# Two transformer blocks on one core: the mixers' work in another order, and the convolution's silu from the hyperbolic tangent

## The diff under test

Seven things change, all of them in the mixers of the first block or for them:

1. In each pair the first turning goes ahead of the next pair's scores, except in the pair after an end (`i - 1 in ends`), where the scores stay first.
2. The last weighing of an end goes ahead of `turn_inverse`, and the first output panel is cut into parts that stand between the last pair's turnings (`LAST_PARTS`).
3. The table `BETWEEN` is new: in layer 0 `pool` 0 goes from pair 7 to pair 4, `pool` 1 from 7 to 6, `wf` 1 from 6 to 7; in layer 1 `pool` 0 goes from 5 to 3, `pool` 1 from the head of pair 6 into it, and the two `pointwise` products come one place later each.
4. `sum` (the squares' sum by matmuls with one column) is cut in two, writes M1 instead of a product's bank, and has a product between its halves; the square root of it (`root`) stands ahead of the next pair's first turning.
5. silu(y) = y/2 (1 + tanh(y/2)): the norm's gain and shift are halved once at the start, VectorE applies them (`tensor_scalar`), ScalarE takes only the tanh, into the free tile of the gated input, and VectorE makes (tanh + 1) times y/2.
6. The split of `wout`'s second weight panel (`high`) moves from the end of the input panels to pair 2 (`weights`).
7. In layer 0 VectorE does ten convolution taps beside pair 0 instead of four, and fewer later.

```diff
-    (4, "a"): [("square",), ("wf", 0, 1)], (4, 0): [("sum", 0)],
+    (4, 0): [("square",), ("wf", 0, 1)],
+    (5, "r"): [("root",)], (5, "a"): [("sum", 0), ("wf", 1, 1), ("sum", 1)], (5, 1): [("spread", 0)],
...
+LAST_PARTS = ((0, 3, 5, 7), (0, 2, 4, 6, 7))
...
                         elif kind == "sum":
-                            claim(step[1])
-                            sum_squares(2, width, LN, out=F[:, 512 * step[1]:512 * step[1] + 8], gap=ACC_AT[1] - NX)
-                            reader[step[1]] = (sd_ready, n["inst"])
+                            _, a = step
+                            if a == 0:
+                                pe.wait_ge(pair_copied, chunk_base(l, i))
+                            n["direct"] += 1
+                            pe.wait_ge(sq_ready, n["direct"])
+                            for tb in range(nb):
+                                t = tb * P + (ACC_AT[1] - NX if tb > 3 else 0)
+                                mm = pe.matmul(M1[:, tb:tb + 1], LN[n["sq"] % 2][:, t:t + P], ones[:, 0:1],
+                                               start=(a == 0 and tb == 0), stop=(a == 1 and tb == nb - 1), skip_group_check=True)
+                            mm.then_inc(sq_used, 1)
...
+                    if c == 0 and (i, "r") in BETWEEN[l]:
+                        pe.wait_ge(sd_ready, n["inst"])
                     wait(pe, pair_copied, at)
...
                     between(i, "a")
-                    if i + 1 < len(pairs):
+                    if i + 1 == len(pairs):
+                        wout(0, *LAST_PARTS[l][0:2])
+                    elif i - 1 in ends:
                         scores(i + 1)
-                    else:
-                        wout(0, 0, 7)
                     for c in range(len(pieces(pairs[i]))):
                         turn_probs(i, c)
+                        if c == 0 and i + 1 < len(pairs) and i - 1 not in ends:
+                            scores(i + 1)
                         if c:
                             weigh(i, c - 1)
                         between(i, c)
+                        if i + 1 == len(pairs):
+                            wout(0, *LAST_PARTS[l][c + 1:c + 3])
+                    weigh(i, c)
                     if i in ends:
                         turn_inverse(i)
-                    weigh(i, c)
...
-                        if j + 2 not in THIRD:
+                        if j + 2 not in THIRD and not (name[:3] == "win" and p == g.n - 1):
                             high(j + 2)
...
+                        elif kind == "root":
+                            root(width, 256, source=M1)
+                        elif kind == "weights":
+                            high(GEMM[f"wout{l}"].j0 + 1)
                         elif kind == "silu":
-                            act.wait_ge(ln_scaled, l + 1)
+                            act.wait_ge(ln_scaled, 2 * l + 2)
                             for a in range(2):
-                                nc.scalar.activation(acc[:, a, 0:wide], acc[:, a, 0:wide], ACT.Silu, scale=pa(f"lng{l}")[:, a:a + 1],
-                                                     bias=pa(f"lnb{l}")[:, a:a + 1]).then_inc(ln_act, 1)
+                                nc.scalar.activation(LN[a][:, 0:wide], acc[:, a, 0:wide], ACT.Tanh).then_inc(ln_tanh, 1)
...
                             for a in range(2):
-                                ins = nc.vector.tensor_tensor(acc[:, a, 0:wide], acc[:, a, 0:wide],
-                                                              F[:, 512 * step[1]:512 * step[1] + wide], ALU.mult)
-                            ins.then_inc(ln_scaled, 1)
+                                nc.vector.tensor_tensor(acc[:, a, 0:wide], acc[:, a, 0:wide],
+                                                        F[:, 512 * step[1]:512 * step[1] + wide], ALU.mult).then_inc(ln_rooted, 1)
+                            for a in range(2):
+                                dve.wait_ge(ln_rooted, 2 * l + a + 1)
+                                nc.vector.tensor_scalar(acc[:, a, 0:wide], acc[:, a, 0:wide], pa(f"lng{l}")[:, a:a + 1],
+                                                        pa(f"lnb{l}")[:, a:a + 1], ALU.mult, ALU.add).then_inc(ln_scaled, 1)
+                        elif kind == "silu":
+                            for a in range(2):
+                                dve.wait_ge(ln_tanh, 2 * l + a + 1)
+                                nc.vector.scalar_tensor_tensor(acc[:, a, 0:wide], LN[a][:, 0:wide], 1.0, acc[:, a, 0:wide],
+                                                               ALU.add, ALU.mult).then_inc(ln_act, 1)
...
-                        conv_taps(((49, 53, 58, 62), (54, 58, 62, 62))[l][i])
+                        conv_taps(((55, 57, 59, 62), (54, 58, 62, 62))[l][i])
```

More of the change, by code:

```diff
@@ L297 @@
     (1, "a"): [("ft", 0), ("ft", 1), ("ft", 2), ("ft", 3)], (1, 0): [("ft", 4)], (1, 1): [("ft", 5)],
-    (2, "a"): [("dft", 0, 0)], (2, 1): [("dft", 0, 1)],
+    (2, "a"): [("dft", 0, 0)], (2, 0): [("weights",)], (2, 1): [("dft", 0, 1)],
     (3, "a"): [("dft", 1, 0)], (3, 1): [("dft", 1, 1)],
-    (4, 1): [("mean", 0)],
-    (5, "a"): [("square",)], (5, 0): [("wf", 0, 0)], (5, 2): [("sum", 0)],
-    (6, "a"): [("wf", 1, 0)], (6, 1): [("spread", 0)],
-    (7, "a"): [("silu",), ("pool", 0, 0)], (7, 1): [("pool", 1, 0)],
+    (4, "a"): [("pool", 0, 0)], (4, 1): [("mean", 0)],
+    (5, 0): [("square",), ("wf", 0, 0)],
+    (6, "r"): [("root",)], (6, "a"): [("sum", 0), ("pool", 1, 0), ("sum", 1)], (6, 1): [("spread", 0)],
+    (7, 1): [("silu",)], (7, 2): [("wf", 1, 0)],
     (8, "a"): [("pointwise", 0, 0)], (8, 1): [("pointwise", 1, 0)],
@@ L307 @@
     (1, "a"): [("ft", 0), ("ft", 1)], (1, 0): [("ft", 2)], (1, 1): [("ft", 3)],
-    (2, "a"): [("dft", 0, 0)], (2, 1): [("dft", 0, 1)],
-    (3, 2): [("mean", 0)],
-    (4, "a"): [("square",), ("wf", 0, 1)], (4, 0): [("sum", 0)],
-    (5, "a"): [("wf", 1, 1)], (5, 0): [("spread", 0)], (5, 1): [("pool", 0, 1)],
-    (6, "a"): [("silu",), ("pool", 1, 1)], (6, 0): [("pointwise", 0, 0)], (6, 1): [("pointwise", 1, 1)],
+    (2, "a"): [("dft", 0, 0)], (2, 0): [("weights",)], (2, 1): [("dft", 0, 1)],
+    (3, 1): [("pool", 0, 1)], (3, 2): [("mean", 0)],
+    (4, 0): [("square",), ("wf", 0, 1)],
+    (5, "r"): [("root",)], (5, "a"): [("sum", 0), ("wf", 1, 1), ("sum", 1)], (5, 1): [("spread", 0)],
+    (6, 0): [("silu",)], (6, 1): [("pool", 1, 1)], (6, 2): [("pointwise", 0, 0)],
+    (7, "a"): [("pointwise", 1, 1)],
 })
+LAST_PARTS = ((0, 3, 5, 7), (0, 2, 4, 6, 7))
 WOUT_ORDER = (0, 2, 3, 4, 5, 6, 7, 1)
@@ L838, in _ @@
                 if j == GEMM["wout0"].j0 + 3:
-                    sp.wait_ge(operand_lo, OPS["mix0"] + mix_order(0)["pool", 1, 0] + 1)
+                    sp.wait_ge(operand_lo, OPS["mix0"] + mix_order(0)["wf", 1, 0] + 1)
                     for own in range(MOD_RING, MOD_RING + 4):
@@ L1239, in between @@
                             mm.then_inc(ln_sum, 1)
-                            reader[0] = reader[1] = (ln_centered, l + 1)
+                            for b in (0, 1)[:2 - l]:
+                                reader[b] = (ln_centered, l + 1)
                         elif kind == "sum":
-                            claim(step[1])
-                            sum_squares(2, width, LN, out=F[:, 512 * step[1]:512 * step[1] + 8], gap=ACC_AT[1] - NX)
-                            reader[step[1]] = (sd_ready, n["inst"])
+                            _, a = step
[8 more added lines that the diff above has]
+                            mm.then_inc(sq_used, 1)
+                            n["sq"] += 1
+                            n["inst"] += a
                         elif kind == "spread":
@@ L1895, in between @@
                             rms([acc[:, a, 0:wide] for a in range(2)], wide, LN, lambda a: None)
-                        elif kind == "sum":
-                            root(width, 256, source=F[:, 512 * step[1]:512 * step[1] + 8])
+                        elif kind == "root":
+                            root(width, 256, source=M1)
+                        elif kind == "weights":
+                            high(GEMM[f"wout{l}"].j0 + 1)
                         elif kind == "silu":
-                            act.wait_ge(ln_scaled, l + 1)
+                            act.wait_ge(ln_scaled, 2 * l + 2)
                             for a in range(2):
-                                nc.scalar.activation(acc[:, a, 0:wide], acc[:, a, 0:wide], ACT.Silu, scale=pa(f"lng{l}")[:, a:a + 1],
-                                                     bias=pa(f"lnb{l}")[:, a:a + 1]).then_inc(ln_act, 1)
+                                nc.scalar.activation(LN[a][:, 0:wide], acc[:, a, 0:wide], ACT.Tanh).then_inc(ln_tanh, 1)
                         elif kind in ("wf", "pointwise", "pool"):
@@ L1942, in mixers @@
                 for i in range(len(pairs)):
+                    between(i, "r")
                     between(i, "a")
@@ L2768, in _ @@
```

(3 more changed lines are left out.)

5 lines of the change are left out of this document (3 added, 2 removed).

## The program it belongs to

```python
def conv_module(a, dw_w, dw_b, ln_g, ln_b, w_pw):
    glu = a[..., :W_CONV] * jax.nn.sigmoid(a[..., W_CONV:])
    y = lax.conv_general_dilated(...) + dw_b            # 31 taps, per channel
    y = jax.nn.silu(layer_norm(y, ln_g, ln_b))
    return y @ w_pw

def mixers_and_ffn(x, p, attn, ...):
    four = fourier_mixer(p[..., OFF_F:OFF_C], w_f)
    conv = conv_module(p[..., OFF_C:OFF_P], dw_w, dw_b, ln_g, ln_b, w_pw)
    pool = pool_mixer(p[..., OFF_P:], w_pl, pl_scale)
    mix = jnp.concatenate([attn, four, conv, pool], axis=-1) @ w_o
    ...
```

## Where the time went without the edit

| | |
|---|---|
| runs | 2178.47 us median, 2173.16 to 2178.79, of three |
| the profiled execution | 2179.04 us; its span in the trace 2177.2 us |
| mean granted clock of TensorE | 0.985 of 2.4 GHz |
| busy share of the span: TensorE, VectorE, ScalarE, GpSimd | 97%, 59%, 39%, 30% |
| mixers of layer 0 | 147.2 to 268.1 us of the span |
| mixers of layer 1 | 960.1 to 1049.4 us of the span |
| HBM read | 207.28 MB, 96 GB/s over the span |

### One profiled run, no edit

One profiled execution on the slowest core, in us unless ns is written; L12 is line 12 of the kernel. 1 busy time (PEld: TensorE's weight loads), 2 busy tenths in 40 slices (PEclk: granted clock), 3 DMA queues, 4 the chain that ended last, 5 costly groups with the idle time before them and its releaser, 6 DMA issues.

```text
span 2177.2 us, 27684 instructions
## 1 busy us (share of the span) xinstructions
PE 2105.4 (97%) x10888; PEld 1752.0 (80%) x10888; DVE 1294.6 (59%) x1801; ACT 845.8 (39%) x1368; POOL 648.8 (30%) x332
## 2 busy tenths in 40 slices
PE   9998899999999999988999999999999999999998
PEld 6885588989999998865778888877788888888757
DVE  5987487777787778888765522256132444442273
ACT  4335426415244254535452222243272222334553
POOL 0010003233222223210444444454234444423302
PEclk9999999999999999999999999999999999989999
DMA  8412241243422424322334232335223333312401
GB/s 322 126 36 82 69 155 40 71 134 99 131 90 86 137 72 145 99 68 88 122 93 148 85 111 83 107 96 145 77 68 90 97 96 98 95 49 62 151 1 58
DMA packets 66784, 216.68 MB, mean 100 GB/s; under 512 B 7904, under 2 KB 12768, under 8 KB 65248
## 3 DMA queue, kind: packets, MB, share of 16 engines
q1 hardware_dynamic: 64208, 208.67, 30.3%
q10 hardware_dynamic: 2448, 6.25, 0.9%
HBM read 207.28 MB, written 2.10 MB: 96 GB/s over the span
## 4 chain that ended last, share of the span: by engine, by line
PE 85%; DVE 7%; ACT 4%; issue 3%; POOL 1%; DMA 0%; DVEq 0%; ACTq 0%
PE prod L936 57%; PE prod L1007 7%; PE misc L1007 5%; PE misc L1026 2%; PE prod L1137 2%; PE prod L1189 1%; PE prod L1280 1%; PE misc L1470 1%; PE misc L1124 1%; PE prod L1101 1%; PE prod L1044 1%; PE misc L1294 1%; PE prod L1036 1%; PE misc L1306 1%; POOL wlo L912 1%
## 5 line engine op out<-in xcount | busy, mean ns | idle before, releaser
L912 POOL TENSOR_TENSOR wlo<-ring,whi 128x1024 fp32r<-128x1024 f32 (+3 forms) x222 | 482.8, 2175 | 1058.6 <-ACT whi L1578 1058.4
L936 PE MATMUL prod<-operand_hi,whi 128*128 128x512 f32 (+1 forms) x1416 | 508.5, 380 | 6.5 <-POOL operand_lo L861 3.5
L936 PE MATMUL prod<-operand_lo,whi 128*128 128x512 f32 (+1 forms) x1416 | 501.7, 375 | 0.0
L936 PE MATMUL prod<-operand_hi,wlo 128*128 128x512 f32 (+1 forms) x1416 | 501.1, 375 | 0.0
L1578 ACT ACTIVATE whi<-ring 128x1024 fp32r<-128x1024 f32 (+3 forms) x249 | 239.7, 963 | 488.8 <-PE prod L936 468.9
L936 PEld LDWEIGHTS prod<-operand_hi,whi 128*128 128x128 f32 x1416 | 253.8, 189 | 64.4 <-issue 7.0
L936 PEld LDWEIGHTS prod<-operand_hi,wlo 128*128 128x128 f32 x1416 | 253.8, 188 | 49.5
L936 PEld LDWEIGHTS prod<-operand_lo,whi 128*128 128x128 f32 x1416 | 254.0, 189 | 46.8
L936 PE MATMUL prod<-hidden_hi,whi 128*128 128x512 f32 (+1 forms) x528 | 188.3, 357 | 2.3 <-DVE hidden_lo L2600 0.9
L936 PE MATMUL prod<-hidden_lo,whi 128*128 128x512 f32 (+1 forms) x528 | 187.9, 356 | 0.0
L936 PE MATMUL prod<-hidden_hi,wlo 128*128 128x512 f32 (+1 forms) x528 | 186.7, 354 | 0.0
(11 more groups left out here) (474 smaller groups left out, 3657.6 us busy)
## 6 DMA issues: line engine op xcount, KB each, us to landing
ring<-in_w SPq DMA_DIRECT2D x228, 512.0 KB, 3.6
modw<-in_wmod SPq DMA_DIRECT2D x68, 512.0 KB, 3.7
ring<-in_w SPq DMA_DIRECT2D x32, 384.0 KB, 3.9
ring<-in_w SPq DMA_DIRECT2D x32, 320.0 KB, 2.9
mod_pair<-in_wpair SPq DMA_DIRECT2D x8, 1024.0 KB, 16.2
ring<-in_wmod SPq DMA_DIRECT2D x12, 512.0 KB, 4.7
resid<-in_xt SPq DMA_DIRECT2D x4, 768.0 KB, 7.1
ring<-in_w SPq DMA_DIRECT2D x12, 192.0 KB, 2.3
```

What stands on the lines that cost most here:

```text
L912: nc.gpsimd.tensor_tensor(wlo_of(j)[:, 0:w], ring[PLACE["panel", j] % RING][:, 0:w], whi_of(j)[:, 0:w].bitcast(F32), ALU.subtract).then_in ...
L936: mm = pe.matmul(G[b][:, t0:t0 + tn], w[:, k * P:(k + 1) * P], a[:, t0:t0 + tn], start=(i == 0 and q == 0), stop=(i == g.kc - 1 and q == 2))
```

## On the chip

Change in run time: +0.22%.

Over 13 runs of each, the median went from 2178.12 to 2182.18 us: ratio 1.0022 (95% interval 1.0013 to 1.0031), 0.22% slower. That is inside the 0.3% that the prediction called no change, 3.7 us above its number.

The account below looks back on a forecast made before the run. TensorE, busy 97% of the span, was taken to bound the kernel, so only its waits and slow clock could pay. 6.1 us gained at full clock less 6.1 for three falls left 2178.5 us median; 8-in-10 range 2168 to 2187.

Parts of the forecast that it names:

- The forecast of no change: Whole kernel: median 2178.5 us, within 0.3% (2172.0 to 2185.0); chance 0.57.
- clock term: TensorE's clock in the mixers: three falls behind waits, 2.04 us each, 6.1 us slower; bounds 0 and 12.2 us.
- The sum: Both mixers: 6.1 us faster at full clock, the middle of 4.7 and 7.4, less 6.1 for falls: nothing left.
- all six places: Possible clock falls: layer 0 pairs 4, 5 with the sums, 7; layer 1 pairs 4, 6, output panel's head; 2.04 us each.
- the first rival: The clock holds: no fall in the mixers, 7.4 us faster, 2171.1 us; chance 0.25.
- The rule of the Trainium skill: TensorE: cycling through PSUM banks idles it often enough that the clock swings; all six falls, 6.1 us slower, 2184.6.
- The walk: Both mixers followed instruction by instruction in the new order at full clock: waits 16.6 and 10.9 us, 7.4 us gained.
- VectorE sets the pace: Rival, mixers: late maxima put VectorE's new 5.7 us on the path and all six falls come, 2190.3 us; chance 0.18.
- The table switch: ScalarE: each switch of activation tables priced at 1.28 us; two tables fewer to load in each layer.
- The drain: ScalarE: the skill adds 1380 ns to a table load, 2.66 us a switch; two switches on the path add 2.8 us.

Follow-up runs that it names:

- both repairs: Changed kernel with the squares back at the head of pair 5 (layer 1: 4) and a product ahead of the pair awaiting the table load: 0.9954 against before, 2164.89 us.

## Afterwards

### Why the prediction was right, and where its steps were off

**The forecast of no change held; its clock term did not.** The run with both repairs has the same work on TensorE and no fall but layer 1's first scores, so its busy time, 98.12 + 77.98 = 176.10 us, is a measure of what falls cost: before lost 186.15 - 176.10 = 10.05 us, the changed kernel 191.78 - 176.10 = 15.68. The step "The sum" made this -6.1 + 6.1: 6.1 us gained at full clock, then three falls of six. In the same terms the mixers show -8.88 + 15.68 = 6.8: waits 1.17 more (I had 3.4), the 10.05 of before gone (I had 8.15), and all six places fallen. The clock term was off by 9.6 us. The forecast came within 3.7 us by luck: the gain at full clock was larger than I took it, which made up for 2.8 of the 9.6, and in the profiled executions the rest of the kernel, of which the sum says nothing, was 3.5 us shorter after the change.

**The count of falls was off, and so was their length.** Six fell where I took three. Four of them cost 1.5 to 1.7 us each, where I took 2.04. But the one in pair 4 of layer 1 cost 3.45, and the one that began in pair 5 went on through the sums, the product between them, a turning and the scores, 7.77 us: 17.8 for the six, 3.0 each. I counted the place as one fall, and held in the first rival that the product between the sums speaks for the clock. That product took 2.91 us instead of 1.54, at half the clock, and did not end the fall; where no long wait stood ahead, the halves kept full clock. How far such a fall goes also varies: the same order with the old silu lost only 1.6 us there (212.6 to 216.1).

**The rule of the Trainium skill** (TensorE: Matmul & The Clock Gate, A second HAM failure mode: psum-queue depth-cycling) was cited for all six falls and 2184.6. For the changed kernel it came nearer than my count. It does not name these places: the same kind of cycling with waits of at most 1.77 us kept a clock of 1.00 in layer 0 in the profile of both repairs.

**The walk's waits came within 0.45 us.** Forecast and measured waits: third turning of pair 5, 2.7 and 2.40; first weighing of pair 4, 1.6 and 1.61; first turning of pair 7, 2.5 and 2.53; `pointwise` 1.3 and 1.2 against 1.40 and 1.18; last copy of pair 8, 0.9 and 0.88; head of the output panel in layer 1, 2.3 and 2.08. `spread` came at 1.32 instead of 1.75. `turn_inverse` of pair 3 was put near 193 and came at 190.59, in an execution that reached the mixers 2.2 us earlier; the wait there, 1.27 for 1.5, now stands at the weighing ahead of it. No 0.69 is left between the first two turnings of pairs 2, 3, 6, 7 and 8. Each layer has two table loads left. TensorE's waits in the mixers, put near 27 us, are 25.2; the three slow stretches are six. The pooling pass that meets GpSimd's subtraction takes 1.62 us (at 179.41) where before it took 0.97, so 0.65 are lost where I counted 0.8. With the waits filled, the mixers are 8.2 us shorter than before with one fall left; the first rival, *the clock holds*, was worked out at 7.4. That rival had about the right size, and the falls kept it from coming.

**VectorE sets the pace** was the wrong rival for this kernel (with the old silu the time is the same), and right for the old order (the tanh alone, 8 us slower) and for pair 3 (the turnings alone, where the passes in the way are old ones). Its mechanism, a queue of VectorE in which passes stand ahead of what TensorE needs, is the one that I named.

**The table switch** at 1.28 us held: exponentials begin at 233.65, 1.29 after the load at 232.36. The drain that the Trainium skill adds (ScalarE: Activation LUTs, What ACT_TABLE_LOAD costs) is not in the rows of this kernel either.

What stays open: why a wait of 1.61 us brings a fall in one execution and not in another, and how often each place falls. Each run has one profile. The wait of 1.61 us in pair 4 stands in nine of them, and behind it the clock fell in eight, all but that of both repairs; the wait of 1.76 to 1.77 at `spread` stands in five, and the clock fell behind it in one. Nor were the cut of the sum, the cut of the output panel, the taps, or the move of `pool` 0 to pair 4 run alone.

### What to carry to other kernels

Walk the new order at full clock first, since that gives the waits; then price the longest of them twice, by their length and by the slow stretch that may follow. To learn which of the two is the loss, fill the waits with idle matmuls: if the time falls, mend the order until no such wait is left, and then leave the fills out. Test the parts of a change alone and together, for here turnings without taps, and the tanh without the new order, each made the kernel slower.

### What the runs showed of the hardware that was not expected

- A wait brings a fall of the clock in one execution and not in another: the falls behind 1.61 us in pair 4 and behind 2.08 at layer 1's output panel are in the profile of the changed kernel and not in that of both repairs, with the waits unchanged; with fills on top of the repairs, the one in pair 4 is there again.
- The one-column sums take 1.50 us for 12 records at full clock, 2.72 at half, so their time goes with TensorE's clock. In two halves the clock held at them in seven profiles of seven (behind a filled wait or one of 0.89 us); with all 24 of layer 0 in one go it fell at them in four of four.
